# Three fused decoder-layer phases on eight cores: VectorE's four products over the samples moved from slots 11, 17 and 23 to slots 8, 15 and 21

## The chip, the cores and the metric

The kernel runs on the 8 cores of one Trainium2 chip, without exchange between the cores. The metric is the device time of one execution, set by the slowest core, in microseconds (us).

## The reference, cut to what matters

One decoder layer is computed for a prompt group (4 x 2048 tokens) and a sample group (128 sequences x 8 tokens). One input projection feeds three head groups, and one output projection with a LayerNorm ends the layer. The change touches the delta-rule group, and there the short causal convolution of q, k and v over the sample tokens:

```python
def causal_dwconv(x, prev, w):
    xp = jnp.concatenate([prev.astype(x.dtype), x], axis=1)
    y = lax.conv_general_dilated(xp, w[:, None, :].astype(x.dtype), ...)
    return y, xp[:, xp.shape[1] - (w.shape[0] - 1):]
...
qkv_c, qkv_state = causal_dwconv(qkv, qkv_prev, qkv_conv_w)   # width 4
qkv_c = jax.nn.silu(qkv_c)
q, k, v = jnp.split(qkv_c, 3, axis=-1)
```

Each of the 128 channels of a head gets its own four weights. For the 8 tokens of a sequence the three rows before them come from `state_qkv_conv`.

## The kernel before, in words

A core has half of one prompt sequence (1024 tokens) and 16 sample sequences (128 tokens). The first phase, up to about 1003 us, does all projections but those of the memory group, the short and the long convolutions and the delta rule of the prompt. The second phase does the delta rule of the samples, the memory attention and the output projection. The change is in the first phase.

**The order of work** is written by hand as a grid: blocks b = -2 to 17, each of 24 slots j = 0 to 23. Every engine walks the grid and issues in each slot what stands there for it; it runs ahead or behind the others as its waits on semaphores let it. `prev(b, j, d)` names the slot d before, so that work for a slot's result stands d slots later in another engine's order. Engines issue in order: what waits holds all that stands behind it on its engine.

**Projections on TensorE (L715).** Pass n = b + 2 computes one head. From n = 8 on it has four outputs x = 0 (k), 1 (v), 2 (q), 3 (gate), each in three chunks jj = 0, 1, 2 of tokens, and a chunk takes 16 matmuls in two slots. So the chunks of x = 0 end in slots 1, 3, 5, those of x = 1 in 7, 9, 11, those of x = 2 in 13, 15, 17 and those of the gate in 19, 21, 23. Two PSUM banks alternate: a chunk's first matmul waits for VectorE's last product over the chunk before the last. The third chunk is 471 columns wide and holds the samples too (an "own" chunk; 24 of them, three in each of blocks 6 to 13).

**What follows a chunk that ends in slot e:**
- e + 1, ScalarE: for an own chunk first four copies (L924 to L928: the history, the sample tokens, the last rows for the output) into `pres`. The first of them waits for the products over the own chunk before it, since `pres` is used again. Then L929, the first product of the prompt's convolution.
- e + 1 and e + 2, VectorE: three products (L1198), two and one; the third frees the PSUM bank.
- e + 3, ScalarE: SiLU of the prompt's part (L961).
- e + 6, VectorE: for an own chunk the four products over the samples, L1212 and three of L1215, from `pres` into `accS`. They wait for the copies and for the SiLU of the own chunk before.
- e + 7, ScalarE: SiLU of `accS` (L966).

In the same slots stand the chain of the inverse (TensorE L809 in slot 11, L818/L823/L831 in slots 12 to 16, ScalarE's copies L985/L987 of their results a slot later, L987 of slot 12 being what L818 of slot 12 waits for; VectorE L1178 in slots 13 to 17), the masked product L1153 (slot 7) and L1166 (slot 9), the recurrence of two heads at once (TensorE L662/L664, L677/L678, L683/L687; VectorE L1098, L1107, L1112; ScalarE L934, L942, L947), the gated norm (L1257, L1264, L1272, L858) and the taps of the long convolution (L1249 on VectorE, L1375/L1377 on GpSimd). Within a slot VectorE does the recurrence, the inverse, L1198, the sample products, the taps, and the gated norm, in this order; ScalarE does the own copies and L929, the recurrence, L961, L966, then L985/L987.

Of the kernel before, what the change touches and what calls it, by code (L numbers as in the profile page):

```python
# [53 lines left out]
def build_nc():  # L54
# [85 lines left out]
    for n in range(18):  # L140
        for (_, x, j) in CHUNKS[n]:
            count_pj((n, x, j), None, ("P", n, x) if n < 17 else ("M", x // 2, x % 2))
# [11 lines left out]
    with ExitStack() as es:  # L154
# [225 lines left out]
        def slot(b, j):  # L380
            return 24 * (b + 2) + j
# [21 lines left out]
        def prev(b, j, d):  # L403

            j -= d
            while j < 0:
                b, j = b - 1, j + 24
            return b, j


        P_MM, P_END = {}, {}
# [10 lines left out]
        CI, CONVN, OWNS = {}, {}, {}  # L422
# [22 lines left out]
        def kind_of(c):  # L445

            return {0: 1, 1: 2, 2: 0}[c[1]]
# [99 lines left out]
        with nc.Block() as block:  # L547
# [314 lines left out]
            def _(e):  # L862
# [30 lines left out]
                for b in range(-2, 18):  # L893
                    for j in range(24):
# [65 lines left out]
                                e.wait_ge(s_aPE, A_PE[n - 2, "T"])  # L960
                            e.activation(out=dst[:, 342 * jj:342 * jj + w], in_=acc[CONVN[c] % 2][:, 0:w], func=AF.Silu).then_inc(s_sil, 1)  # L961

                        for c in P_END.get(prev(b, j, 7), []):
                            if c in OWNS:
                                e.wait_ge(s_cvS, OWNS[c])
                                e.activation(out=(kTs, vTs, qTs)[c[1]][:, c[0] % 8, :], in_=accS[:].rearrange("p s l -> p (s l)"), func=AF.Silu).then_inc(s_silS, 1)  # L966
# [35 lines left out]
                        if slot(b, j) in C_SG:  # L1002
                            c, jj = C_SG[slot(b, j)]
# [19 lines left out]
            def _(e):  # L1023
# [59 lines left out]
                for b in range(-2, 18):  # L1083
                    for j in range(24):
# [116 lines left out]
                                else:  # L1201
                                    ins.then_inc(s_cv, 1)

                        for c in P_END.get(prev(b, j, 6), []):
                            if c not in OWNS:
                                continue
                            m, fc = OWNS[c], 8 * kind_of(c) + c[0] % 8
                            cw = [pv[:, PV_QW + 4 * fc + q:PV_QW + 4 * fc + q + 1] for q in range(4)]
                            e.wait_ge(s_pre, m)
                            if m > 1:  # L1210
                                e.wait_ge(s_silS, m - 1)
                            o.inc(e.tensor_scalar(out=accS[:], in0=pres[:, :, 3:11], scalar1=cw[3], scalar2=None, op0=ALU.mult))  # L1212
                            for q in range(3):
                                o.wait()
                                ins = e.scalar_tensor_tensor(out=accS[:], in0=pres[:, :, q:q + 8], scalar=cw[q], in1=accS[:], op0=ALU.mult, op1=ALU.add)  # L1215
                                if q == 2:
                                    ins.then_inc(s_cvS, 1)
                                else:
                                    o.inc(ins)

                        if slot(b, j) in C_GLU:
                            c, jj = C_GLU[slot(b, j)]
# [955 lines left out]
```

## Time and profile before

| | |
|---|---|
| three runs | 1327.37, 1328.01, 1331.43 us, median 1328.01 |
| profiled execution | 1329.01 us, span of its slowest core 1327.5 us (1.5 us lie around it) |
| spans of the 8 cores | 1309.5 to 1327.5 us |
| busy: TensorE, VectorE, ScalarE, GpSimd | 1058.8 (80%), 844.0 (64%), 598.0 (45%), 580.8 us (44%) |
| stretch with own chunks | about 434 to 884 us, eight blocks of 54 to 60 us |
| block 6 (434 to 490 us): TensorE, VectorE busy, granted clock | 46.87, 45.02 us, 0.90 |
| block 10 (666 to 722 us) | 47.80, 42.70 us, 1.00 |
| block 13 (830 to 884 us) | 46.88, 40.86 us, 0.94 |

An average over the span tells little here, since each slot has its own limit. The views to read are the waits of TensorE, ScalarE and VectorE within these blocks, and the timelines of a few slots. A number in square brackets at the end of a timeline row is the time that the engine sat idle before it, with what ended the wait.

### The profile page before, as it was taken

How to read it: one execution, taken by the hardware profiler on the slowest of the kernel's cores; microseconds unless marked ns; L12 is line 12 of the kernel's file. 1: busy time of each engine (PE TensorE's matmuls, PEld its weight loads, DVE VectorE, ACT ScalarE, POOL GpSimd, SP SyncE). 2: the span in 40 equal slices, each digit the busy share in tenths (PEclk: the TensorE clock that was granted, in tenths of full speed). 3: DMA queues.
4: the chain of work that ended last, by engine and by line, in shares of the span. 5: the costliest groups of instructions: out<-in, count | busy, mean ns of one | idle time of the engine just before them, and what ended most of it. 6: DMA issues, size and time to landing. Idle time of an engine off the chain costs nothing. (4 is left out here: it accounts for less than half of the span.)

```text
span 1327.5 us, 33096 instructions; the slowest of 8 cores (1309.5 to 1327.5 us)
## 1 busy us (share of the span) xinstructions
PE 1058.8 (80%) x11234; PEld 632.6 (48%) x11252; DVE 844.0 (64%) x1593; ACT 598.0 (45%) x1420; POOL 580.8 (44%) x629
## 2 busy tenths in 40 slices
PE   1777998878778788888888899889756877599994
PEld 0445554545454454555555555556543445244442
DVE  0244458788766888767687887765441455457776
ACT  0344555444443443454555555555441555323433
POOL 2032157878788686413144242342311002246753
PEclk9787999989989798999999999899978889699998
DMA  9981131140403322222222222322547658868863
GB/s 141 157 143 18 29 56 18 20 73 17 74 3 55 54 38 35 52 38 35 49 39 40 46 43 52 67 38 50 99 83 120 122 94 162 188 222 239 244 212 115
DMA packets 56067, 112.18 MB, mean 85 GB/s; under 512 B 21072, under 2 KB 35792, under 8 KB 53072
## 3 DMA queue, kind: packets, MB, share of 16 engines
q0 software_dynamic: 23712, 66.79, 30.5%
q1 hardware_dynamic: 32192, 43.28, 11.3%
q8 instruction: 95, 1.56, 0.5%
q14 instruction: 68, 0.56, 0.1%
HBM read 156.38 MB, written 21.07 MB: 134 GB/s over the span
## 5 line engine op out<-in xcount | busy, mean ns | idle before, releaser
L715 PE MATMUL ps<-t 128*128 128x345 bf16 (+3 forms) x2496 | 489.7, 340 | 55.9 <-DMA t<-xp 32.8
L715 PEld LDWEIGHTS ps<-t 128*128 128x128 bf16 x2496 | 232.3, 102 | 198.3 <-issue 62.4
L1198 DVE SCALAR_TENSOR_TENSOR t<-ps,t 128x342 f32<-128x342 f32 (+1 forms) x360 | 204.5, 569 | 101.1 <-ACT t L929 85.5
L1249 DVE SCALAR_TENSOR_TENSOR t<-t 128x1024 f32<-128x1024 f32 x120 | 162.4, 1353 | 4.9
L210 POOL DMA_DIRECT2D t<-w_blk x76 | 45.4, 598 | 236.7 <-PE ps L715 161.3
L1660 PE MATMUL ps<-t 128*128 128x512 bf16 x558 | 130.3, 386 | 5.9 <-DVE t L1845 4.3
L1356 POOL TENSOR_TENSOR t<-t 128x342 bf16<-128x342 bf16 (+1 forms) x72 | 65.4, 908 | 156.5 <-ACT t L961 155.0
L1375 POOL TENSOR_SCALAR t<-t 128x128 f32<-128x128 f32 x120 | 99.3, 828 | 14.2 <-POOL t L1377 11.7
L1178 DVE TENSOR_TENSOR t<-ps,t 128x512 bf16<-128x512 f32 x85 | 58.6, 690 | 71.8 <-PE ps L831 70.5
L929 ACT ACTIVATE t<-ps,t 128x342 f32<-128x342 f32 (+1 forms) x120 | 65.8, 549 | 84.5 <-PE ps L715 83.9
L947 ACT CAST t<-t 128x128 bf16<-128x128 f32 x128 | 38.3, 299 | 138.5 <-DVE t L1107 109.5
L1660 PEld LDWEIGHTS ps<-t 128*128 128x128 bf16 x576 | 54.5, 99 | 70.0 <-issue 8.9
L733 PE MATMUL ps<-t 128*128 128x394 bf16 x384 | 83.4, 338 | 4.0 <-ACT t L1008 2.2
L961 ACT ACTIVATE t<-t 128x342 bf16<-128x342 f32 (+1 forms) x120 | 58.8, 490 | 61.0 <-DVE t L1198 60.6
L1377 POOL TENSOR_TENSOR t<-t 128x128 f32<-128x128 f32 x120 | 75.5, 629 | 17.8
L228 PE MATMUL ps<-t 128*128 128x384 bf16 x384 | 72.4, 346 | 5.4 <-PEq L547 5.4
L662 PE MATMUL ps<-t 128*128 128x128 bf16 x120 | 27.5, 229 | 58.2 <-ACT t L947 57.2
L1080 DVE TENSOR_TENSOR t<-ps,t 128x1024 bf16<-128x1024 bf16 x34 | 41.4, 1217 | 33.6 <-PE ps L784 15.0
L1107 DVE SCALAR_TENSOR_TENSOR t<-t,ps 128x128 f32<-128x128 f32 x120 | 40.3, 340 | 33.5 <-PE ps L687 27.6
L1389 POOL TENSOR_TENSOR t<-t 128x2 f32<-128x2 f32 x32 | 22.4, 701 | 79.6 <-DVE t L1257 79.6
L228 PEld LDWEIGHTS ps<-t 128*128 128x128 bf16 x384 | 39.3, 103 | 37.5 <-issue 16.5
L1339 POOL TENSOR_TENSOR t<-t 64x512 bf16<-64x512 bf16 x34 | 43.4, 1276 | 26.5 <-DVE t L1153 23.7
(254 smaller groups left out, 2026.8 us busy)
## 6 DMA issues: line engine op xcount, KB each, us to landing
t<-w_blk POOLq DMA_DIRECT2D x76, 512.0 KB, 5.3
t<-xres SPq DMA_DIRECT2D x18, 512.0 KB, 5.2
t<-sdelta SPq DMA_DIRECT2D x16, 512.0 KB, 7.1
odelta_s<-t SPq DMA_DIRECT2D x16, 512.0 KB, 4.9
y<-t SPq DMA_DIRECT2D x8, 1024.0 KB, 4.6
t<-w_out POOLq DMA_DIRECT2D x3, 2048.0 KB, 28.0
t<-xo POOLq DMA_DIRECT2D x2, 2364.0 KB, 66.6
t<-ck POOLq DMA_DIRECT2D x4, 1024.0 KB, 9.8
```

Source lines behind the costliest of these rows:

```text
L228: ins = e.matmul(out=psb[bank][:, 0:n], lhsT=wt(w)[:, k, :], rhs=xO[:, k, c0:c0 + n], start=k == 0, stop=k == 15)
L715: ins = e.matmul(out=psb[ci % 2][:, 0:n_], lhsT=wt(w)[:, k, :], rhs=m[:, k, c0:c0 + n_], start=k == 0, stop=k == 15)
L733: ins = e.matmul(out=psb[4][:, 0:w], lhsT=wt(("C", c, x))[:, k, :], rhs=xO[:, k, c0:c0 + w], start=k == 0, stop=k == 15)
L929: e.activation(out=acc[CONVN[c] % 2][:, 0:w], in_=bk[:, 3:3 + w], func=AF.Copy, scale=pv[:, PV_QW + 4 * fc + 3:PV_QW + 4 * fc + 4]).then_i ...
L961: e.activation(out=dst[:, 342 * jj:342 * jj + w], in_=acc[CONVN[c] % 2][:, 0:w], func=AF.Silu).then_inc(s_sil, 1)
L1178: e.tensor_tensor(out=Yn[:].rearrange("p t n -> p (t n)"), in0=psb[7], in1=Yb[(k - 1) % 2][:].rearrange("p t n -> p (t n)"), op=ALU.add).t ...
L1198: ins = e.scalar_tensor_tensor(out=av[:, 0:w], in0=bk[:, q:q + w], scalar=pv[:, PV_QW + 4 * fc + q:PV_QW + 4 * fc + q + 1], in1=av[:, 0:w] ...
L1249: o.inc(e.scalar_tensor_tensor(out=hv, in0=src, scalar=cw, in1=hv, op0=ALU.mult, op1=ALU.add))
L1356: e.tensor_tensor(out=dst[:, a0:a0 + w], in0=q[:, a0:a0 + w], in1=q[:, a0:a0 + w], op=ALU.mult).then_inc(s_sqr, 1)
L1375: o.inc(e.tensor_scalar(out=utap[:], in0=usamp[:, :, q:q + 8], scalar1=cw, scalar2=None, op0=ALU.mult))
L1377: ins = e.tensor_tensor(out=hs, in0=hs, in1=utap[:], op=ALU.add)
L1660: ins = e.matmul(out=psb[OB[u]][:], lhsT=mixT[:, k, 128 * ti:128 * ti + 128], rhs=wo[k // 4][:, k % 4, 512 * nb:512 * nb + 512], start=k = ...
```

## The change

The four sample products of an own chunk are issued in slot e + 3 for x = 0 columns of the projection (k, e = 5, so slot 8) and in slot e + 4 for v and q (slots 15 and 21), in place of e + 6 (slots 11, 17, 23). ScalarE's SiLU of them stands in slot e + 6 (11, 17, 23) in place of e + 7 (12, 18 and 0 of the next block). No instruction is added or taken away, no shape changes.

```diff
-                        for c in P_END.get(prev(b, j, 7), []):
+                        for c in P_END.get(prev(b, j, 6), []):
                             if c in OWNS:
                                 e.wait_ge(s_cvS, OWNS[c])
                                 e.activation(...accS..., func=AF.Silu).then_inc(s_silS, 1)
...
-                        for c in P_END.get(prev(b, j, 6), []):
-                            if c not in OWNS:
+                        for c in P_END.get(prev(b, j, 3), []) + P_END.get(prev(b, j, 4), []):
+                            if c not in OWNS or c not in P_END[prev(b, j, 3 if c[1] == 0 else 4)]:
                                 continue
```

VectorE, block 10, from the two L1198 of slot 8 to those of slot 12, before. L1166 belongs to slot 9; of the three L1198 in a row the first is slot 9's, the other two slot 10's; L1107, L1112 and one L1198 are slot 11's:

```order
L1198 SCALAR_TENSOR_TENSOR t<-ps,t 128x342 x2
L1249 SCALAR_TENSOR_TENSOR t<-t 128x1024
L1166 TENSOR_TENSOR t<-ps,t 128x512 x2
L1198 SCALAR_TENSOR_TENSOR t<-ps,t 128x342 x3
L1107 SCALAR_TENSOR_TENSOR t<-t,ps 128x128
L1112 TENSOR_TENSOR t<-ps,t 128x128
L1198 SCALAR_TENSOR_TENSOR t<-ps,t 128x342
L1212 TENSOR_SCALAR t<-t 128x128
L1215 SCALAR_TENSOR_TENSOR t<-t 128x128 x3
L1107 SCALAR_TENSOR_TENSOR t<-t,ps 128x128
L1112 TENSOR_TENSOR t<-ps,t 128x128
L1198 SCALAR_TENSOR_TENSOR t<-ps,t 128x340 x2
```

The same piece now:

```order
L1198 SCALAR_TENSOR_TENSOR t<-ps,t 128x342 x2
L1212 TENSOR_SCALAR t<-t 128x128
L1215 SCALAR_TENSOR_TENSOR t<-t 128x128 x3
L1249 SCALAR_TENSOR_TENSOR t<-t 128x1024
L1166 TENSOR_TENSOR t<-ps,t 128x512 x2
L1198 SCALAR_TENSOR_TENSOR t<-ps,t 128x342 x3
L1107 SCALAR_TENSOR_TENSOR t<-t,ps 128x128
L1112 TENSOR_TENSOR t<-ps,t 128x128
L1198 SCALAR_TENSOR_TENSOR t<-ps,t 128x342
L1107 SCALAR_TENSOR_TENSOR t<-t,ps 128x128
L1112 TENSOR_TENSOR t<-ps,t 128x128
L1198 SCALAR_TENSOR_TENSOR t<-ps,t 128x340 x2
```

The sample products have moved ahead of a tap, of L1166 and of the L1198 that frees TensorE's bank for slot 10.

VectorE, block 10, from slot 15's L1178 to slot 18's L1107, before:

```order
L1178 TENSOR_TENSOR t<-ps,t 128x512
L1198 SCALAR_TENSOR_TENSOR t<-ps,t 128x342
L1264 TENSOR_TENSOR t<-t 128x256
L1178 TENSOR_TENSOR t<-ps,t 128x512
L1198 SCALAR_TENSOR_TENSOR t<-ps,t 128x342 x2
L1107 SCALAR_TENSOR_TENSOR t<-t,ps 128x128
L1112 TENSOR_TENSOR t<-ps,t 128x128
L1178 TENSOR_TENSOR t<-ps,t 128x512
L1198 SCALAR_TENSOR_TENSOR t<-ps,t 128x342
L1212 TENSOR_SCALAR t<-t 128x128
L1215 SCALAR_TENSOR_TENSOR t<-t 128x128 x3
L1272 SCALAR_TENSOR_TENSOR t<-ps,t 128x256
```

The same piece now:

```order
L1178 TENSOR_TENSOR t<-ps,t 128x512
L1198 SCALAR_TENSOR_TENSOR t<-ps,t 128x342
L1212 TENSOR_SCALAR t<-t 128x128
L1215 SCALAR_TENSOR_TENSOR t<-t 128x128 x3
L1264 TENSOR_TENSOR t<-t 128x256
L1178 TENSOR_TENSOR t<-ps,t 128x512
L1198 SCALAR_TENSOR_TENSOR t<-ps,t 128x342 x2
L1107 SCALAR_TENSOR_TENSOR t<-t,ps 128x128
L1112 TENSOR_TENSOR t<-ps,t 128x128
L1178 TENSOR_TENSOR t<-ps,t 128x512
L1198 SCALAR_TENSOR_TENSOR t<-ps,t 128x342
L1272 SCALAR_TENSOR_TENSOR t<-ps,t 128x256
```

Here the products have moved ahead of slot 16's L1178, and nothing of theirs stands between slot 17's L1198 and slot 18.

ScalarE, block 10, slots 11 and 12, before:

```order
L947 CAST t<-t 128x128
L924 COPY t<-t 128x16x3
L926 COPY t<-ps 128x16x8
L927 COPY t<-ps 128x48
L928 COPY t<-ps 128x3
L929 ACTIVATE t<-ps,t 128x340
L947 CAST t<-t 128x128
L961 ACTIVATE t<-t 128x342
L966 ACTIVATE t<-t 128x128
L985 CAST t<-ps 128x512
L987 CAST t<-ps 128x512
```

and now:

```order
L947 CAST t<-t 128x128
L966 ACTIVATE t<-t 128x128
L924 COPY t<-t 128x16x3
L926 COPY t<-ps 128x16x8
L927 COPY t<-ps 128x48
L928 COPY t<-ps 128x3
L929 ACTIVATE t<-ps,t 128x340
L947 CAST t<-t 128x128
L961 ACTIVATE t<-t 128x342
L985 CAST t<-ps 128x512
L987 CAST t<-ps 128x512
```

L966 has moved from behind the copies to ahead of them. On TensorE nothing moves.

## Rows read from the trace of the kernel before

**Rows 1.** Waits of TensorE from 430 to 890 us: us in total, times, longest us

```profile
PE ps L715 <- DVE t L1198: 18.8, 23, 1.3
PE ps L818 <- ACT t L987: 17.8, 8, 3.8
```

**Rows 2.** ScalarE's line L924: what ended the idle time before it, us, times

```profile
  DVE t L1215: 38.4, 16
```

**Rows 3.** Timeline of VectorE, block 10, slots 8 to 12: start us, us, instruction

```profile
680.92 1.64 DVE L1249 SCALAR_TENSOR_TENSOR t<-t 128x1024 f32<-128x1024 f32 x1
...
683.69 1.72 DVE L1198 SCALAR_TENSOR_TENSOR t<-ps,t 128x342 f32<-128x342 f32 x3
...
686.26 0.28 DVE L1212 TENSOR_SCALAR t<-t 128x128 f32<-128x128 f32 x1
...
687.82 0.34 DVE L1107 SCALAR_TENSOR_TENSOR t<-t,ps 128x128 f32<-128x128 f32 x1
```

**Rows 4.** Timeline of TensorE, block 10, slots 10 to 12

```profile
684.39 1.76 PE L715 MATMUL ps<-t 128*128 128x471 bf16 x8 [1.26 <-DVE t L1198]
...
687.79 0.69 PE L809 MATMUL ps<-t 64*64 64x64 bf16 x32
...
691.06 0.44 PE L818 MATMUL ps<-t 64*64 64x64 bf16 x16 [1.17 <-ACT t L987]
```

**Rows 5.** Timeline of ScalarE, block 10, slot 12

```profile
688.18 0.24 ACT L924 COPY t<-t 128x48 f32<-128x48 f32 x1 [2.13 <-DVE t L1215]
...
689.63 0.32 ACT L966 ACTIVATE t<-t 128x128 bf16<-128x128 f32 x1
```

**Rows 6.** Timeline of ScalarE, slot 12 of blocks 6, 7, 8 and 13

```profile
452.12 0.24 ACT L924 COPY t<-t 128x48 f32<-128x48 f32 x1 [2.34 <-DVE t L1215]
...
512.03 0.30 ACT L947 CAST t<-t 128x128 bf16<-128x128 f32 x1 [0.59 <-DVE t L1107]
...
571.99 0.24 ACT L924 COPY t<-t 128x48 f32<-128x48 f32 x1 [2.06 <-DVE t L1215]
...
853.69 0.24 ACT L924 COPY t<-t 128x48 f32<-128x48 f32 x1 [2.05 <-DVE t L1215]
```

**Rows 7.** Timeline of TensorE, end of slot 11 in blocks 6, 8 and 13

```profile
449.52 0.69 PE L809 MATMUL ps<-t 64*64 64x64 bf16 x32
...
570.24 0.69 PE L809 MATMUL ps<-t 64*64 64x64 bf16 x32
...
852.68 0.69 PE L809 MATMUL ps<-t 64*64 64x64 bf16 x32
```

**Rows 8.** Timeline of VectorE, block 13, slot 9

```profile
847.16 1.29 DVE L1166 TENSOR_TENSOR t<-ps,t 128x512 bf16<-128x512 f32 x2 [1.55 <-PE ps L794]
```

**Rows 9.** Timeline of VectorE, block 10, slots 16 and 17

```profile
699.70 0.69 DVE L1178 TENSOR_TENSOR t<-ps,t 128x512 bf16<-128x512 f32 x1 [1.07 <-PE ps L831]
...
703.18 0.28 DVE L1212 TENSOR_SCALAR t<-t 128x128 f32<-128x128 f32 x1
```

**Rows 10.** Timeline of TensorE, slots 18 to 20 of blocks 8, 10 and 12

```profile
591.60 0.22 PE L662 MATMUL ps<-t 128*128 128x128 bf16 x1 [0.71 <-ACT t L947]
...
709.25 0.21 PE L677 MATMUL ps<-t 64*64 64x128 bf16 x1 [1.21 <-DVE t L1098]
...
816.08 0.22 PE L662 MATMUL ps<-t 128*128 128x128 bf16 x1 [0.83 <-ACT t L947]
```

**Rows 11.** Timeline of TensorE, the projection matmuls of slot 13 in blocks 6, 10 and 13

```profile
456.38 2.45 PE L715 MATMUL ps<-t 128*128 128x345 bf16 x8
...
692.06 1.34 PE L715 MATMUL ps<-t 128*128 128x345 bf16 x8
...
858.03 2.51 PE L715 MATMUL ps<-t 128*128 128x345 bf16 x8
```

**Rows 12.** Timeline of VectorE, block 7, slot 11

```profile
508.08 0.52 DVE L1212 TENSOR_SCALAR t<-t 128x128 f32<-128x128 f32 x1
...
510.21 1.48 DVE L1249 SCALAR_TENSOR_TENSOR t<-t 128x1024 f32<-128x1024 f32 x1
```

## The prediction

> **What bounds the kernel now.** I read the waits of TensorE between 430 and 890 us first, since this is where the eight blocks with sample chunks lie. TensorE is the engine with the least idle time there, and it waits for VectorE's L1198 (18.8 us in 23 waits) and for ScalarE's L987 (17.8 us in 8 waits, one in each block) [rows 1]. Then I read what ScalarE's own copies wait for. All of it that counts is L1215, the products that the change moves: 38.4 us in 16 waits, 2.4 us each [rows 2]. These are the copies of v in slot 12 and of q in slot 18; those of k in slot 6 find their products long done. So there are 16 places to look at, and 38.4 us is not the gain: the question at each is what ScalarE, VectorE and TensorE would wait for once L1215 is out of the way.
>
> **The price of the moved work.** In block 10 L1212 starts at 686.26 and the instruction behind the products at 687.82 [rows 3]: they hold VectorE for 1.56 us. Moving them takes 1.56 us from behind slot 11 (or 17) and puts it into slot 8 (or 15). Where VectorE has no idle time between the two places, all that stands between them comes 1.56 us later and what stands behind comes when it did.
>
> **Slot 12.** In block 10 VectorE is busy without a gap from 680.92, where the products will now stand, to the end of slot 11. The L1198 of slot 9 (start 683.69) frees TensorE's bank for slot 10, and TensorE already waits 1.26 us for it before 684.39 [rows 3, 4]. It will wait 1.56 us longer. Its chunk ends where L809 starts, at 687.79, only 0.39 us ahead of ScalarE's copies at 688.18 [rows 4, 5]. So the copies, now waiting for the chunk alone, start at 687.79 + 1.56 + 0.05 = 689.40, which is 1.2 us later than before. L966 no longer stands behind the copies, worth 0.2 us (a step of ScalarE at its 0.32 us [rows 5], overlapped), and L818 starts 1.05 us later than 691.06. Blocks 11 and 12 look alike: +3.15 us for the three.
> The other blocks have more room between chunk and copies. In block 6 it is 452.12 - 449.52 = 2.6 us [rows 6, 7]. The chunk comes 1.5 us later, VectorE's L1107 keeps ScalarE until about 0.55 us before the old start, and with L966 L818 gains 0.75 us. In block 8 it is 571.99 - 570.24 = 1.75 us, the chunk is 1.4 us late, and the gain is 0.25 + 0.2; block 9 gives 0.4. In block 7 ScalarE's next cast at 512.03 waits for an L1107 of slot 12 that does not move [rows 6], so only L966's 0.2 us are left. Block 13 is the one with a hole in the right place: VectorE waits 1.55 us before L1166 in slot 9 [rows 8], which takes in the products whole. The chunk still ends at 852.68, the copies start 0.9 us before 853.69 [rows 6, 7], the L1107 that ScalarE's next cast waits for comes 1.56 us earlier, and L818 with L966 out of the way 1.5 us. Sum: -0.75 - 0.2 - 0.45 - 0.4 + 3.15 - 1.5 = **0 us**. What was won against L1215 is given back to L1198. The ends of this term: -4 us if the bank's late release found slack in blocks 10 to 12, +5 us if also the products themselves became slower (below).
>
> **Slot 18.** In block 10 VectorE is idle 1.07 us before slot 16's L1178 [rows 9]. The products in slot 15 fill that, and 0.5 us of them stays as a delay. From slot 17 on VectorE is 1.56 - 0.5 = 1.1 us early (what followed L1212 at 703.18 now starts there), and ScalarE's copies, L929, slot 18's L1198 and slot 20's L1098 follow. TensorE waits 1.21 us for that L1098 at 709.25 [rows 10]; it starts 1.1 us earlier. From there to slot 4 TensorE has no idle time, so the gain is kept. Blocks 6, 7, 9, 10 and 11 look like this: 5 x 1.1 = 5.4 us. In block 8 only 0.71 us of idle time stands there [rows 10], gain 0.65. In blocks 12 and 13 TensorE waits 0.83 us at L662 [rows 10], but half a microsecond of delay hits slot 18's projection first, which already waits for L1198; I take 0.2 each. Sum: **-6.5 us**. Ends: 0, and -11.9 us, all the idle time of TensorE in slots 18 to 20 of the eight blocks.
>
> **Slot 23.** The products leave it for slot 21, where VectorE has idle time or taps that nobody waits for, and L966 leaves slot 0. No DMA is moved, and nothing on SP's or GpSimd's queue is passed. L966 now stands ahead of the copies in slots 12 and 18, but its products are three or two slots old there, so it waits for nothing. I cost both at nothing; the cover is TensorE, which is busy without a gap there. If it were gone, the L1107 of slot 22 would be 0.85 us late in two blocks.
>
> **The clock.** In blocks 6, 7, 8, 9 and 13 the projection matmuls of slot 13 take 2.2 to 2.51 us (2.45 the first, 2.51 the last), in block 10 1.34 us [rows 11]: the half level of 1.2 GHz, granted after TensorE had idled 2.2 to 3.8 us ahead of L818, against 1.17 in block 10. The five cost 5.5 us over 1.34. With the chunk late and L818 not, this idle time falls to 0.6 to 2.1 us in all five, and I expect the full level: **-5.5 us**. But idle time of TensorE moves to slot 10, where it becomes 1.9 to 2.8 us in seven blocks. If the half level follows there, eight matmuls cost 1.76 us more (their time in slot 10 once again [rows 4]). I take two such slots: **+3.5 us**. Ends: 0 and 14 x 1.76 = 25 us.
>
> **Sum.** 0 - 6.5 - 5.5 + 3.5 = -8.5 us. Against the profiled execution's 1329.01 us that is 1320.5; this execution lies 1.0 us above the median, so against the median of the runs I say 1319.5 us. A change of under 0.3% (4 us) could not be told from none in this kernel.
>
> **A rule that speaks against it.** In block 7, beside GpSimd's taps, the four sample products hold VectorE for 510.21 - 508.08 = 2.13 us instead of 1.56 [rows 12]. I charge nothing for that in slot 8: the tap that follows slot 8's L1198 today takes 1.64 us, against 1.48 in block 7 [rows 3, 12], so that the delay is there already and would only change its victim. The Trainium skill (SBUF — State Buffer, "SBUF: two separate sides") says that a VectorE operation with two SBUF inputs and a GpSimd operation that reads SBUF lock each other out for a whole instruction. By that rule the three L1215, which read two SBUF tensors, would be the ones to stand in slot 8.
>
> **Rivals.**
> - *More gain* (1314 us): no half level follows the idle time in slot 10, and slot 18 gives nearer to 8 us: -5.5 - 8. For it: in block 10 the slots after 1.26 and 1.17 us of idle ran at the full level. Against: 2.8 us is more than any that stayed unpunished in slot 12.
> - *No difference* (1327 us): the products in slot 8 take the 2.13 us of block 7 wherever the bank's release is on the path, 8 x 0.57 = 4.6 us, and two more slots 10 run at the half level, 3.5 us: -8.5 + 8.1. It is here that the rule of the ports would show. That TensorE just waits for L1198 where it waited for L987 is the same rival seen from TensorE.
> - *Slower* (1338 us): the half level follows the idle time in slot 10 in all seven blocks where the product is in the way, and covers slots 10 and 11: 25 us in place of 3.5 give 1319.5 + 21 = 1341, less where a slot is covered only in part. It decides from about seven half-level slots on (12 us divided by 1.76). For it: each of the five waits over 2.1 us in slot 12 was followed by it. Against: those stood among 64-column matmuls, these among projections.
> - *The change does nothing*: the copies would still wait for L1215. In block 10 there are four slots between them now, so I give this nothing of its own.
>
> **Chances.** Forecast 0.55 (1316 to 1323), more gain 0.17, no difference 0.20, slower 0.08. So faster by over 0.3% (below 1324.0) 0.72, within it 0.20, slower 0.08. The range 1312 to 1327 us leaves out the slower case and the far ends of slot 18.
>
> **What would show it.** L924's wait for L1215 gone in slots 12 and 18, in its place a wait for TensorE's L715 in slot 12 of blocks 10 to 12. TensorE's wait for L1198 in slot 10 up from 1.26 to about 2.8 us in block 10. L677 of slot 20 no longer waiting. Slot 13's projections at 1.34 us. The prediction is wrong in its main term if slots 18 to 20 keep their idle time, and wrong in slot 12 if block 10's L818 does not come later after slot 9 than before.

## The result, and the profile after

| | before | after |
|---|---|---|
| five runs, median | 1328.01 us (1327.37 to 1332.21) | 1337.82 us (1335.36 to 1341.5) |
| ratio | | 1.0066, 95% interval 1.0041 to 1.0091 |
| profiled execution | 1329.01 us | 1337.12 us |
| spans of the eight cores | 1309.5 to 1327.5, mean 1319.6 us | 1319.5 to 1335.6, mean 1326.9 us |

The changed kernel is slower by 9.8 us by the medians and by 8.8 by the ratio (interval 5.4 to 12.1 us), where 8.5 us of gain were forecast. The waits of the slowest core (core 7) between 430 and 890 us, after the change (engine, line, what it waited for: us in total, times, the longest):

```profile
PE ps L715 <- DVE t L1198: 34.7, 25, 3.8
...
PE ps L818 <- ACT t L987: 7.6, 8, 1.0
...
PE ps L677 <- DVE t L1098: 2.6, 4, 1.0
...
ACT t L924 <- PE ps L715: 27.0, 15, 3.6
```

Against [rows 1, 2]: the wait of ScalarE's copies for L1215 is gone, as meant, and L818's wait for L987 fell from 17.8 to 7.6 us. TensorE's wait for L1198 rose from 18.8 to 34.7 us. (The rows before are of core 0; core 7 of the kernel before has 17.6 us at L818 and 19.6 at L1198.) Waits alone do not tell the whole loss, so here is VectorE in block 10, slots 8 to 10, of the same core (start, duration, engine, line, operation; x is how many instructions the row holds):

```profile
678.30 1.24 DVE L1198 SCALAR_TENSOR_TENSOR t<-ps,t 128x342 f32<-128x342 f32 x2
679.46 0.83 DVE L1212 TENSOR_SCALAR t<-t 128x128 f32<-128x128 f32 x1
680.39 1.82 DVE L1215 SCALAR_TENSOR_TENSOR t<-t 128x128 f32<-128x128 f32 x3
682.14 1.28 DVE L1249 SCALAR_TENSOR_TENSOR t<-t 128x1024 f32<-128x1024 f32 x1
683.33 1.28 DVE L1166 TENSOR_TENSOR t<-ps,t 128x512 bf16<-128x512 f32 x2
684.53 1.72 DVE L1198 SCALAR_TENSOR_TENSOR t<-ps,t 128x342 f32<-128x342 f32 x3
```

The products hold VectorE from 679.46 to 682.14, 2.68 us in place of the 1.56 of [rows 3]. L1249 behind them takes 1.28 us where it took 1.64 there. What GpSimd does in that time:

```profile
677.76 2.44 POOL L1339 TENSOR_TENSOR t<-t 64x512 bf16<-64x512 bf16 x2 [1.57 <-DVE t L1153]
680.41 0.75 POOL L1356 TENSOR_TENSOR t<-t 128x340 bf16<-128x340 bf16 x1 [0.20 <-POOL t L1339]
```

L1339 ends at 680.20, and L1212, which takes 0.28 us in slot 15 (below), ends 0.09 us after it. L1356 ends at 681.16, and the first of the three L1215 alone takes 0.92 us, to 681.31. So the four short products were held up twice. In the kernel before (core 0, the tap from 680.92 [rows 3]) L1356 came out the other way:

```profile
681.69 1.49 POOL L1356 TENSOR_TENSOR t<-t 128x340 bf16<-128x340 bf16 x1 [0.20 <-POOL t L1339]
```

There the one long tap was held up once, by L1339, and then L1356 took 1.49 us beside it in place of 0.75. The cost shows on TensorE, slots 9 to 13 of block 10:

```profile
681.64 0.22 PE L687 MATMUL ps<-t 128*128 128x128 bf16 x1
685.24 3.06 PE L715 MATMUL ps<-t 128*128 128x471 bf16 x8 [3.38 <-DVE t L1198]
...
688.31 2.08 PE L715 MATMUL ps<-t 128*128 128x471 bf16 x8
690.32 0.69 PE L809 MATMUL ps<-t 64*64 64x64 bf16 x32
...
691.08 1.34 PE L715 MATMUL ps<-t 128*128 128x345 bf16 x8
693.39 0.44 PE L818 MATMUL ps<-t 64*64 64x64 bf16 x16 [0.97 <-ACT t L987]
```

The wait for the bank is 3.38 us in place of 1.26 [rows 4], and the eight projections after it take 3.06 us, then 2.08, where 1.76 is the time at the full level. The view by windows has it too: the stretch, its length, then busy us and (x) instructions of TensorE, its weight loads, VectorE, ScalarE and GpSimd, the granted clock, and two figures of the DMA. The first line is the idle stretch, the second slots 10 and 11:

```profile
680.60:685.20 4.60, 1.25 (x15) 0.88 (x13) 4.39 (x8) 1.06 (x3) 0.56 (x1) 1.00 0.00 0
...
684.90:690.30 5.40, 5.06 (x18) 2.15 (x18) 2.73 (x8) 1.86 (x4) 0.00 (x0) 0.68 0.00 0
```

The granted clock is 1.00 up to the end of the wait and 0.68 over slots 10 and 11, so it is at the half level (1.2 GHz) for most of them. Slot 13's projections take 1.34 us in all eight blocks of all cores. VectorE in slots 15 and 16 of block 10:

```profile
700.56 0.28 DVE L1212 TENSOR_SCALAR t<-t 128x128 f32<-128x128 f32 x1
700.94 1.26 DVE L1215 SCALAR_TENSOR_TENSOR t<-t 128x128 f32<-128x128 f32 x3
702.12 0.41 DVE L1264 TENSOR_TENSOR t<-t 128x256 bf16<-128x256 f32 x1
702.46 0.68 DVE L1178 TENSOR_TENSOR t<-ps,t 128x512 bf16<-128x512 f32 x1
```

Here the products take their 1.56 us. The hole of 1.07 us ahead of slot 16's L1178 [rows 9] is filled, as forecast.

**Where the time went, all cores.** The table cuts each of the eight blocks at the starts of TensorE's groups (L789 in slot 6, L800 in slot 9, L809 in slot 11, L818 in slot 12, L837 in slot 18, L845 in slot 20), sums over the eight blocks and takes the mean of the eight cores, in us:

| stretch | before | after | difference |
|---|---|---|---|
| slot 6 to 9 | 51.8 | 52.8 | +1.0 |
| slot 9 to 11, TensorE idle | 5.5 | 21.4 | +15.9 |
| slot 9 to 11, the rest | 32.6 | 41.6 | +9.0 |
| slot 11 to 12 | 35.0 | 24.9 | -10.1 |
| slot 12 to 18, TensorE idle | 6.0 | 12.0 | +6.0 |
| slot 12 to 18, the rest | 115.0 | 109.4 | -5.6 |
| slot 18 to 20 | 44.6 | 33.7 | -10.9 |
| slot 20 to the next 6 | 168.7 | 169.5 | +0.8 |

"The rest" holds the same matmuls in both kernels, so its difference is the clock. With 1.3 us that had come up ahead of block 6 the sum is 7.4 us. The mean of the spans differs by 7.3. The gains of slots 12, 13 and 18 to 20 all came, with 6.0 us of new idle time between slots 12 and 18. Slots 9 to 11 cost 24.9 us and took the gains back and more.

### The profile page after: what moved, and what is told of

Its sections match the earlier page's. It is cut to its first block and busy times, and to the rows that moved or that the text cites. A ratio compares the mean times of both kernels' runs of the same rounds, so it can differ in the third digit from the quotient of the medians.

```text
span 1335.6 us, 33114 instructions; the slowest of 8 cores (1319.5 to 1335.6 us)
## 1 busy us (share of the span) xinstructions
PE 1067.8 (80%) x11252; PEld 633.8 (47%) x11252; DVE 848.1 (63%) x1593; ACT 600.3 (45%) x1420; POOL 573.9 (43%) x629
## 3 DMA queue, kind: packets, MB, share of 16 engines
q8 instruction: 95, 1.56, 0.5%
## 5 line engine op out<-in xcount | busy, mean ns | idle before, releaser
L715 PE MATMUL ps<-t 128*128 128x345 bf16 (+3 forms) x2496 | 495.8, 342 | 73.1 <-DVE t L1198 37.7
L715 PEld LDWEIGHTS ps<-t 128*128 128x128 bf16 x2496 | 233.5, 102 | 219.1 <-issue 91.7
L1198 DVE SCALAR_TENSOR_TENSOR t<-ps,t 128x342 f32<-128x342 f32 (+1 forms) x360 | 204.2, 568 | 114.7 <-ACT t L929 99.0
L1249 DVE SCALAR_TENSOR_TENSOR t<-t 128x1024 f32<-128x1024 f32 x120 | 161.3, 1345 | 4.4
L1660 PE MATMUL ps<-t 128*128 128x512 bf16 x576 | 133.2, 387 | 3.7 <-DVE t L1845 3.7
L1356 POOL TENSOR_TENSOR t<-t 128x342 bf16<-128x342 bf16 (+1 forms) x72 | 60.1, 835 | 147.0 <-ACT t L961 145.5
L1375 POOL TENSOR_SCALAR t<-t 128x128 f32<-128x128 f32 x120 | 95.1, 793 | 14.2 <-POOL t L1377 11.7
L1178 DVE TENSOR_TENSOR t<-ps,t 128x512 bf16<-128x512 f32 x85 | 58.4, 687 | 56.8 <-PE ps L831 55.8
L1377 POOL TENSOR_TENSOR t<-t 128x128 f32<-128x128 f32 x120 | 78.0, 650 | 17.8
L1107 DVE SCALAR_TENSOR_TENSOR t<-t,ps 128x128 f32<-128x128 f32 x120 | 40.4, 340 | 30.7 <-PE ps L687 25.5
L1339 POOL TENSOR_TENSOR t<-t 64x512 bf16<-64x512 bf16 x34 | 43.5, 1279 | 28.5 <-DVE t L1153 25.8
L934 ACT ACTIVATE t<-ps,t 128x128 bf16<-128x128 f32 x128 | 46.8, 366 | 18.1 <-PE ps L678 18.0
```

Of the source, the lines that this page charges most:

```text
L715: ins = e.matmul(out=psb[ci % 2][:, 0:n_], lhsT=wt(w)[:, k, :], rhs=m[:, k, c0:c0 + n_], start=k == 0, stop=k == 15)
L1178: e.tensor_tensor(out=Yn[:].rearrange("p t n -> p (t n)"), in0=psb[7], in1=Yb[(k - 1) % 2][:].rearrange("p t n -> p (t n)"), op=ALU.add).t ...
L1198: ins = e.scalar_tensor_tensor(out=av[:, 0:w], in0=bk[:, q:q + w], scalar=pv[:, PV_QW + 4 * fc + q:PV_QW + 4 * fc + q + 1], in1=av[:, 0:w] ...
L1249: o.inc(e.scalar_tensor_tensor(out=hv, in0=src, scalar=cw, in1=hv, op0=ALU.mult, op1=ALU.add))
L1356: e.tensor_tensor(out=dst[:, a0:a0 + w], in0=q[:, a0:a0 + w], in1=q[:, a0:a0 + w], op=ALU.mult).then_inc(s_sqr, 1)
L1375: o.inc(e.tensor_scalar(out=utap[:], in0=usamp[:, :, q:q + 8], scalar1=cw, scalar2=None, op0=ALU.mult))
```

## The experiments

There were twelve runs, of eleven kernels. Ratios are to the kernel before, run in turn with them (4 to 13 executions each; its median was 1326.5, 1327.82 or 1326.93 us by the group of runs), with the 95% interval. The tables by stretch are means of the cores of one profiled execution.

**Which of the moves costs.** Four variants of the one loop header (its number is the distance in slots from the chunk's end), with k, v, q in this order:

```diff
 # before: 6, 6, 6   changed: 3, 4, 4   e1: 3, 6, 6   e2: 6, 4, 4   e3: 4, 4, 4   e4: 5, 4, 4
-for c in P_END.get(prev(b, j, 6), []):
-    if c not in OWNS:
+for c in P_END.get(prev(b, j, 3), []) + P_END.get(prev(b, j, 6), []):      # e1
+    if c not in OWNS or c not in P_END.get(prev(b, j, (3, 6, 6)[c[1]]), []):
```

ScalarE's SiLU stays in e + 7 in the first two and is in e + 6 in the other two.

> Only k's products move (slot 11 to slot 8); v's and q's stay in slots 17 and 23, and ScalarE's SiLU of the samples stays in slots 12, 18 and 0. Theory A (the loss sits in slots 9 to 11: the products in slot 8 hold back slot 9's L1198, TensorE idles over 3 us ahead of slot 10 and works slots 10 and 11 at the half level): the whole loss of those slots is here, about 25 us over the eight blocks, less the 10 us that L818 gets back in slot 12, and without the gain of slots 18 to 20 (11 us): 1328 + 15 = 1343 us, range 1338 to 1348. Rival B (the loss is the moves of v's and q's products and of the SiLU, slot 8 is neutral as forecast): 1322 to 1328 us.

> Only v's and q's products move (slots 17 and 23 to 15 and 21); k's stay in slot 11, the SiLU in slots 12, 18 and 0. Theory A: slots 9 to 11 are as in the kernel before (TensorE's wait ahead of slot 10 about 1.3 us in block 10, slots 10 and 11 at the full level in six of the eight blocks as there), slot 12 still waits for k's products, and slots 18 to 20 give their 11 us: 1317 us, range 1314 to 1321. Rival B (v and q are the loss, by products lengthened beside other engines or a later slot 16): 1328 us or more.

> As the changed kernel, but k's products stand in slot 9, behind that slot's L1198 q=2, so that they no longer stand ahead of the release of the bank of slot 10. Theory A: TensorE's wait ahead of slot 10 is back at about 1.3 us and the half level in slots 10 and 11 is gone, while slots 12 and 18 keep what the change gave them: 1308 to 1316 us; what the products now hold back is L1107 of slot 10 and the first two L1198 of slot 9 stand in front of them. Rival C (it is the amount of VectorE's work between slot 8 and slot 11 that counts, not whether it stands ahead of the release): within 4 us of the changed kernel, 1334 to 1342 us.

> As the changed kernel, but k's products stand in slot 10, one slot later again. Theory A: 1308 to 1316 us, like the variant with slot 9; if VectorE is behind, the products now end later, ScalarE's copies of v in slot 12 may wait for them again by up to 1 us, and the bank of slot 11 (freed by the L1198 of slot 11's neighbour) could be late. Rival C: 1334 to 1342 us, as the changed kernel.

| kernel | median us | ratio | slot 9 to 11 | 11 to 12 | 12 to 18 | 18 to 20 |
|---|---|---|---|---|---|---|
| before | 1326.5 | 1 | 38.0 | 35.0 | 121.0 | 44.6 |
| changed | 1337.82 (other rounds) | 1.0066 | 62.9 | 24.9 | 121.5 | 33.7 |
| e1, k in slot 8 alone | 1341.44 | 1.0106 (1.0086 to 1.0126) | 64.0 | 26.3 | 117.0 | 44.7 |
| e2, v and q alone | 1319.5 | 0.9942 (0.9931 to 0.9954) | 38.1 | 35.2 | 125.8 | 33.2 |
| e3, k in slot 9 | 1314.94 | 0.9904 (0.9890 to 0.9919) | 38.1 | 32.7 | 122.7 | 33.6 |
| e4, k in slot 10 | 1316.9 | 0.9923 (0.9910 to 0.9936) | 37.8 | 33.1 | 123.6 | 33.6 |

The loss lies in k's move to slot 8. Alone it costs 14.1 us (1.0106), and v's and q's alone bring 7.7 (0.9942). Together that is +6.4 us, within the interval of the changed kernel (5.4 to 12.1 us). One slot later, behind the L1198 that frees the bank, the same four products cost slots 9 to 11 nothing, and the kernel is 1% faster than before. e1, e2 and e3 came out in their ranges; e4 missed its range by 0.9 us (1308 to 1316 expected). For e2 I had expected 11 us of gain and 7.7 came: I had left out that v's and q's move costs 4.8 us in slots 12 to 18 (121.0 to 125.8). VectorE and TensorE in e3, block 10, core 7:

```profile
671.66 1.65 DVE L1249 SCALAR_TENSOR_TENSOR t<-t 128x1024 f32<-128x1024 f32 x1
673.23 1.27 DVE L1166 TENSOR_TENSOR t<-ps,t 128x512 bf16<-128x512 f32 x2
674.43 0.56 DVE L1198 SCALAR_TENSOR_TENSOR t<-ps,t 128x342 f32<-128x342 f32 x1
674.91 0.27 DVE L1212 TENSOR_SCALAR t<-t 128x128 f32<-128x128 f32 x1
675.28 1.26 DVE L1215 SCALAR_TENSOR_TENSOR t<-t 128x128 f32<-128x128 f32 x3
676.46 1.25 DVE L1198 SCALAR_TENSOR_TENSOR t<-ps,t 128x342 f32<-128x342 f32 x2
```

```profile
675.13 1.16 PE L715 MATMUL ps<-t 128*128 128x471 bf16 x5 [1.26 <-DVE t L1198]
...
676.84 1.76 PE L715 MATMUL ps<-t 128*128 128x471 bf16 x8
```

The L1198 that frees the bank runs alone at 674.43, the products behind it at their quiet length, and TensorE waits the 1.26 us of [rows 4]. (The first PE row counts five of the eight matmuls, since the stretch shown ends at 676 us; all eight take 1.76 us.) The tap L1249 is back at 1.65 us: it is what GpSimd holds up again.

**Do the products' length and GpSimd matter?** GpSimd's two L1339 were cut to one tile of eight in blocks 6 to 13, in the changed kernel and in the one before:

```diff
+y = 1 if 6 <= b < 14 else 8
-ins = e.tensor_tensor(out=Yb[0][i:i + 64, :, :], in0=P0[i:i + 64, :, i:i + 64], ...
+ins = e.tensor_tensor(out=Yb[0][i:i + 64, 0:y, :], in0=P0[i:i + 64, 0:y, i:i + 64], ...
```

The seven other tiles keep old numbers.

> The changed kernel, but GpSimd's two L1339 (1.22 us each) work on one of eight tiles in blocks 6 to 13, so that little of GpSimd runs beside k's products in slot 8; the seven tiles left out keep old numbers, so the outputs are not the reference's. Theory P (the port: the products in slot 8 take up to 1.9 us in place of 0.8, from start to end of the four, because GpSimd's L1339 runs beside them, and that is a third to a half of the added wait): the four products go to 0.8 to 1.2 us in all blocks, TensorE's wait ahead of slot 10 falls by about 0.8 us in five blocks, half of the half-level slots go: 8 to 12 us below the changed kernel, 1325 to 1330 us. Theory Q (the length of the products beside GpSimd is nobody's bound; their place alone counts): within 4 us of the changed kernel's 1337.

> The kernel before with the same L1339 cut to one tile of eight in blocks 6 to 13, the yardstick for the run above; seven tiles are left out, so the outputs are not the reference's. In the kernel before GpSimd's L1339 stands beside L1198 and L1249 of slot 8. Theory P: 0 to 4 us below the kernel before (1322 to 1327 us), less than the same cut brings in the changed kernel. Theory Q: the same difference as there.

| kernel | median us | ratio | slot 9 to 11, idle | the rest |
|---|---|---|---|---|
| before | 1327.82 | 1 | 5.5 | 32.6 |
| before, L1339 cut | 1324.08 | 0.9974 (0.9959 to 0.9988) | 4.1 | 32.5 |
| changed | 1337.82 (other rounds) | 1.0066 | 21.4 | 41.6 |
| changed, L1339 cut | 1323.61 | 0.9971 (0.9953 to 0.9989) | 15.4 | 36.2 |

VectorE and TensorE of the changed kernel with L1339 cut, block 10, core 7:

```profile
672.78 0.28 DVE L1212 TENSOR_SCALAR t<-t 128x128 f32<-128x128 f32 x1
673.16 1.26 DVE L1215 SCALAR_TENSOR_TENSOR t<-t 128x128 f32<-128x128 f32 x3
674.34 1.28 DVE L1249 SCALAR_TENSOR_TENSOR t<-t 128x1024 f32<-128x1024 f32 x1
```

```profile
677.45 1.76 PE L715 MATMUL ps<-t 128*128 128x471 bf16 x8 [2.29 <-DVE t L1198]
```

The products are back at 1.56 us, the wait is 2.29 in place of 3.38, and the full level holds. From the start of L1212 to the start of the instruction behind the last L1215, k's four products took 19.5 us over the eight blocks in the changed kernel and 13.2 with L1339 cut (means of the cores; 8 x 1.56 is 12.5). With L1339 cut, L1356 runs early and no longer stands beside the products either, so the run removes both. The cut brings the changed kernel 0.0095 (12.6 us) and the kernel before 0.0026 (3.5 us), so the meeting of the products with GpSimd costs 9 us, give or take 4.5 by the intervals. The traces say 10.0: (21.4 - 15.4) - (5.5 - 4.1) = 4.6 us of idle time and (41.6 - 36.2) - (32.6 - 32.5) = 5.3 us of clock, with rounding. I had expected 8 to 12 us off the changed kernel (1325 to 1330 us). It was 12.6 and the time below the range, and of the price of the change nothing is left. Nor is its gain there: with L1339 cut in both kernels the change is worth nothing (0.9971 and 0.9974), where -8.5 us were forecast, so GpSimd explains about half of the 18.3 us between forecast and result.

**Does the length count, or the place?**

```diff
+ins = e.tensor_scalar(out=accS[:], in0=pres[:, :, 3:11], scalar1=cw[3], scalar2=None, op0=ALU.mult)
+if c[1] == 0:
+    ins.then_inc(s_cvS, 1)
+    continue
+o.inc(ins)
```

Of k's four products only the first is done; its sample outputs are wrong.

> The changed kernel, but of k's four sample products in slot 8 only the first (L1212, 0.28 us) is done; the three L1215 of k are left out, so k's sample outputs are not the reference's. Theory A (the loss follows from how long the products hold VectorE ahead of the release): TensorE's wait ahead of slot 10 grows by 0.3 to 0.5 us instead of 1.9 us on average, no half level in slots 10 and 11, slots 12 and 18 keep their gain: 1312 to 1319 us. If not the length but the mere place did it (an additional wait, say on the copies or on the SiLU before): 1330 us or more.

1309.27 us, ratio 0.9856 (0.9835 to 0.9878). TensorE idles 7.3 us in slots 9 to 11 and the rest is 32.7, so no half level. In block 10 of core 7:

```profile
662.17 0.52 DVE L1212 TENSOR_SCALAR t<-t 128x128 f32<-128x128 f32 x1
...
665.72 1.76 PE L715 MATMUL ps<-t 128*128 128x471 bf16 x8 [1.31 <-DVE t L1198]
```

An instruction with all the waits of the four, but short, in the same place does no harm: it is length that counts. The run came out 3 us below my range (1312 to 1319). Slot 11 to 12 takes 25.3 us here and 24.9 in the changed kernel, against 32.7 in e3: that difference is what e3's products in slot 9 still cost on their way to slot 12.

**Is it the clock, or only what one sees beside the waits?** More work for TensorE ahead of where it would idle, into a chunk of v whose sums are then wrong:

```diff
 for k in range(k0, k1 + 1):
-    ins = e.matmul(out=psb[ci % 2][:, 0:n_], lhsT=wt(w)[:, k, :], rhs=m[:, k, c0:c0 + n_], ...
+    for i in range(1 + 2 * (j == 9 and b in (6, 8, 10, 11, 12) and 9 <= k < 15)):
+        ins = e.matmul(out=psb[ci % 2][:, 0:n_], lhsT=wt(w)[:, k, :], rhs=m[:, k, c0:c0 + n_], ...
```

> The changed kernel with more work for TensorE: in slot 9 of blocks 6, 8, 10, 11 and 12 twelve of the projection's matmuls are done again (128x345, 0.14 us each at the full level, 1.7 us a block, 8.5 us in all), ahead of the wait for the bank of slot 10, into a chunk of v whose sums are then not the reference's. Theory A with the clock as its second half (the idle time of 3 to 4 us ahead of slot 10 is followed by the half level in slots 10 and 11): the matmuls fit into the idle time, which falls to 1.5 to 2.4 us, slots 10 and 11 run at the full level, and the kernel gets faster by 6 to 10 us, 1327 to 1332 us. If the clock is not set by that idle time: 0 to 8 us slower, 1337 to 1345 us.

> A second look, for its trace, at the kernel with 60 more matmuls in slot 9, which was timed at 1329.0 us. Theory A with the clock: TensorE's idle time in slots 9 to 11 falls from 21.4 us (the changed kernel, mean of the cores over the eight blocks) to about 13, its busy time there is 32.6 + 8.5 = 41 us at the full level where it was 41.6 us with the half level, and the rest of the gain must be in fewer half-level slots of blocks 6 to 12.

1329.02 us, ratio 1.0005 (0.9992 to 1.0018), and 1328.22 us in the second look, a single execution. With 60 matmuls more the kernel is 0.6% (8 us) faster than the changed one. The second look, block 10 of core 7 (lines below L715 are one further down here, so L716 is L715 and L1199 is L1198; two of slot 9's 20 matmuls start before the stretch shown):

```profile
671.73 2.82 PE L716 MATMUL ps<-t 128*128 128x345 bf16 x18
...
676.71 1.76 PE L716 MATMUL ps<-t 128*128 128x471 bf16 x8 [1.61 <-DVE t L1199]
...
678.42 1.76 PE L716 MATMUL ps<-t 128*128 128x471 bf16 x8
```

And the windows view of its slots 10 and 11, with the granted clock at 1.00:

```profile
676.30:680.20 3.90, 3.49 (x22) 1.70 (x24) 2.80 (x8) 1.86 (x4) 0.00 (x0) 1.00 0.01 4
```

The added work stands ahead of L800, in slots 6 to 9 (59.8 us for 52.8, +7.0), and not in slots 9 to 11, where my expectation of the second look had put it. There idle time is 14.1 us (21.4 in the changed kernel) and the rest 35.0 (41.6). So 7.0 us of new work went into idle time, which fell by 7.3, and 6.6 us of clock were won. The clock is a cost of its own, and it follows the idle time.

How closely? In the changed kernel the half level (at least six projections of slots 10 and 11 slowed) came in 38 of 64 cases (eight blocks, eight cores). By TensorE's longest gap between two starts in slots 9 to 11:

| block | gap, us | half level in slots 10, 11 |
|---|---|---|
| 6 | 1.7 to 3.9 | in 5 of 8 cores |
| 7 | 2.4 to 2.5 | 2 |
| 8 | 4.0 to 4.1 | 8 |
| 9 | 1.9 to 2.4 | 0 |
| 10 | 3.1 to 3.6 | 8 |
| 11 | 3.6 | 7 |
| 12 | 3.3 | 6 |
| 13 | 0.9, and 2.4 in two cores | the two with 2.4 |

In the kernel before, with gaps up to 1.6 us, it came in none of 64. The gap alone does not decide it: with the fill, 2.4 us in block 7 was followed by it in no core, 2.3 us in block 8 in four, and 2.4 us in block 13 in seven.

**Could v's products stand better?** Two variants of e3, and one with the SiLU left where it was:

```diff
-if c not in OWNS or c not in P_END.get(prev(b, j, (4, 4, 4)[c[1]]), []):   # e3
+if c not in OWNS or c not in P_END.get(prev(b, j, (4, 5, 4)[c[1]]), []):   # e9; e10: (4, 3, 4)
```

> As the variant with k's products in slot 9, but v's stand in slot 16 in place of 15, so behind slot 16's L1178. The moves of v and q cost 4.8 us between L818 of slot 12 and slot 18 (shown by the run that moves only these two) and gave 11.4 us in slots 18 to 20. Theory R (the 4.8 us are slot 16's L1178, which stands behind the products of slot 15): they come back in part, and the gain of slots 18 to 20 stays: 1309 to 1313 us. If they are not: 1315 us or more, with the products now ahead of L1198 and L1107 of slots 16 and 17.

> The same with v's products in slot 14. Theory R: the products now stand ahead of slot 15's L1178, the delay moves one slot forward and is the same or larger: 1314 to 1320 us.

> As the variant with k's products in slot 9, but ScalarE's SiLU of the samples stays in slots 12, 18 and 0 (as before the change). The SiLU's move was costed at 0.2 us of gain in slots 12 and 18: with it undone 1315 to 1319 us, 0 to 4 us above the variant's 1315. If the SiLU's place matters more, slot 11 to 12 takes over 4 us longer.

| kernel | median us | ratio | slot 12 to 18, idle | the rest |
|---|---|---|---|---|
| e3, v in slot 15 | 1314.94 | 0.9904 (0.9890 to 0.9919) | 11.3 | 111.4 |
| e9, v in slot 16 | 1323.18 | 0.9970 (0.9956 to 0.9984) | 16.0 | 112.7 |
| e10, v in slot 14 | 1327.58 | 1.0000 (0.9986 to 1.0015) | 17.4 | 115.9 |
| e11, e3 with the old SiLU | 1318.13 | 0.9925 (0.9903 to 0.9947) | | |

The ratio of e3 is from its own rounds. Theory R fell: v's products in slot 16 give nothing back and cost another 6 us in slots 12 to 18 (122.7 to 128.7), 9 us by the ratios. VectorE in e9, block 10 of core 1:

```profile
692.44 0.69 DVE L1178 TENSOR_TENSOR t<-ps,t 128x512 bf16<-128x512 f32 x1 [1.08 <-PE ps L831]
693.05 1.24 DVE L1198 SCALAR_TENSOR_TENSOR t<-ps,t 128x342 f32<-128x342 f32 x2
694.21 0.28 DVE L1212 TENSOR_SCALAR t<-t 128x128 f32<-128x128 f32 x1
694.59 1.26 DVE L1215 SCALAR_TENSOR_TENSOR t<-t 128x128 f32<-128x128 f32 x3
695.77 0.34 DVE L1107 SCALAR_TENSOR_TENSOR t<-t,ps 128x128 f32<-128x128 f32 x1
```

In slot 16 the products stand behind the hole of 1.08 us, which stays empty, and hold up L1107 for their whole 1.56 us. In slot 15 they fill the hole and only the 0.5 us over it are a delay. e10 is 7.6 us above its range (1314 to 1320), and the reason is only read, not tested: the same hole stands there, and TensorE waits 11.0 us at L823 for L987 (2.4 in e9, both core 0). In e11 the two places of the SiLU cannot be told apart by the time of the kernel (the intervals overlap). Slot 11 to 12 takes 34.3 us with the old one and 32.7 with the new, 0.2 us a block, which is what I had costed for it in slot 12.

## Why the prediction was wrong

The ledger by the prediction's own terms, in us, with what the traces gave (means of the cores):

| term | forecast | measured |
|---|---|---|
| longer wait ahead of slot 10 | +10.5 | +15.9 (+11.3 with L1339 cut) |
| half level in slots 10 and 11 | +3.5 | +9.0 (+3.7 with L1339 cut) |
| slot 11 to 12, given back | -10.5 | -10.1 |
| half level of slot 13 gone | -5.5 | -5.6 |
| slots 15 to 20, v and q | -6.5 | -6.1 (-10.9 in 18 to 20, +4.8 in 12 to 18 by e2) |
| all else | 0 | +4.3 |

The 10.5 us are what stood in the prediction's slot 12 as chunks coming about 1.5 us later in seven blocks, given back so that the sum was 0 (its terms add up to -0.15).

- **The step that failed** is "I charge nothing for that in slot 8", because "the delay is there already and would only change its victim". The delay does change its victim, but it is not the same for both. Beside L1339 the tap lost 0.36 us (1.64 for 1.28), and the four short products, beside L1339 and the L1356 behind it, lose 1.12 (2.68 for 1.56). The balance of 0.76 us in block 10 stands ahead of the bank's release. My own row of block 7 [rows 12] had 0.57 us of it. In time the step is worth 9 to 10 us of the 18.3 us that the forecast was off, by a longer wait (4.6) and by more of the half level behind it (5.3).
- L1212, 0.28 us long by itself, took 0.83 us and ended 0.09 us after L1339, and the two L1198 ahead of it, which read PSUM and SBUF while L1339 ran, kept their 1.24 us. The Trainium skill (SBUF — State Buffer, "SBUF: two separate sides") says that VectorE and GpSimd share one pair of ports, locked by whichever starts first for its whole instruction; on VectorE's side that holds for operations in a mode that uses two ports, and, against a GpSimd operation that reads SBUF, for those with two SBUF inputs. The trace agrees. I had named that rule for the three L1215 alone, and priced it only inside a rival.
- **The clock's term** was right for the wait that I had reckoned with (3.7 us for 3.5 when L1339 is cut), and mis-sized for the wait that came: 3.38 us in place of 2.29 in block 10, and over the eight blocks 5.3 us more of the half level.
- **Slots 12 and 13** came as forecast, by size and by mechanism: L924's wait for L1215 is gone, TensorE idles 0.8 to 1.3 us ahead of L818 in every block and core (0.6 to 2.1 forecast for the five that had the half level), and slot 13's projections run at the full level.
- **Slots 15 to 20** came near by size, -6.1 for -6.5, but not by mechanism, and that is luck. Slots 18 to 20 gave 10.9 us, near the far end of 11.9. Against it TensorE idles 4.8 us more in slots 12 to 18 (e2), which I had put at nothing; on core 7 of the changed kernel it waits 4.5 us at L831 for L987 and L1178, a wait that the kernel before does not have. And L677 was to wait no longer: in block 10 it still waits 0.97 us, for 1.21. I had called the prediction wrong in its main term if slots 18 to 20 kept their idle time. They did not, and it was wrong all the same, since the test looked at the gains alone.
- **The rivals.** "Slower" had the time (1338) but not the sum: it wanted 21 us of clock above the forecast. What came above it was 5.5 us of clock and 5.4 of waits. "No difference" had the cause, the ports, and its 8 x 0.57 = 4.6 us meets the 4.6 us of idle time that GpSimd costs, in part by chance, since the products grew by 19.5 - 13.2 = 6.3 us. I had treated the two as alternatives, and the ports are what brought on more of the clock.
- **Open:** the 4.3 us of "all else" (1.3 ahead of block 6, 1.0 in slots 6 to 9, 0.8 after slot 20, 1.2 of idle time in slots 12 to 18), and 2.4 us by which the median moved more than the mean of the cores. Part may be the spread between executions: e3 has -0.7, +0.3 and -0.1 in the first three. The 2.4 us would fit the wider spread of slots 9 to 11 over the cores (58.3 to 65.9 us, before 37.5 to 38.6), as the slowest core sets the time. Neither was tried by itself. The traces carry such a spread too: e5's profiled execution was 4.1 us below its median (1319.55 and 1323.61), and by the traces the change with L1339 cut is worth -4.7 us where the medians say -0.5.

## What to carry to other kernels

Before work is moved ahead on an engine that issues in order, look at what stands right behind its new place and whom that releases. Here one slot lay between a loss of 0.7% and a gain of 1%, since VectorE's next slot holds the instruction that frees a PSUM bank; the best kernel is e3, with k's products behind that instruction and v's ahead of a hole, 1314.94 us against 1326.5. Price moved work by the row where it already stood beside what it will stand beside, and put costs that feed each other (a longer wait, then the clock) into one case.

## What the hardware showed

- An operation of VectorE with one SBUF input was held up by GpSimd as well as those with two: L1212 took 0.83 us for 0.28 beside L1339. Those with one PSUM and one SBUF input were not. Four short operations lost 1.12 us in the place where one long one lost 0.36.
- The granted clock stayed at 1.00 through the whole idle stretch of 3.38 us and was at the half level for most of the work behind it (0.68), so the price of the idle time shows up in rows that wait for nothing. 60 more matmuls put ahead of such stretches made the kernel 8 us faster.
